# Squares of each sub-layer's result summed over the chunks on VectorE, one product with ones per block of columns

### What does this kernel compute?

```python
# D_MODEL 1024, D_FF 2816; per core 1024 prompt (context) tokens and 512 own latent tokens
# (+ 288 halo latent tokens that layer 1's attention needs)
def _rmsnorm(x, g):
    y = xf * lax.rsqrt(jnp.mean(xf * xf, axis=-1, keepdims=True) + EPS)
    return (y * g).astype(x.dtype)

def _swiglu(h, w_gate, w_up, w_down):
    return (jax.nn.silu(h @ w_gate) * (h @ w_up)) @ w_down

for i in range(2):                      # the same for prompt tokens p and latent tokens s
    h = _rmsnorm(x, g[0]) * (1.0 + sc_m) + sh_m
    m = _fourier_mix(h, w_out) if i == 0 else attention(h) @ w_out
    x = x + gt_m * _rmsnorm(m, g[1])
    f = _rmsnorm(x, g[2]) * (1.0 + sc_f) + sh_f
    x = x + gt_f * _rmsnorm(_swiglu(f, w_gate, w_up, w_down), g[3])
```

### What does the change do?

The square of chunk 0 goes to a float32 buffer acc, one for each block, in the room of the two sg buffers of the FFN's up half. VectorE adds the square of each later chunk to it; the addition of the last one writes the sum in bfloat16 into that chunk's sq buffer, and TensorE makes one product with ones of it. Two stages differ: "p.f" stays as it was, and "s.1" sums chunks 0 to 6 and makes a second product for chunk 7. Waits keep the users of the shared room apart (`free_sum`, and one at the head of `ffn_up` and of the prompt's attention).

```diff
+        acc = [sb("acc%d" % i, O_SG + 2048 * i, (512,), F32) for i in range(2)]
...
+        def summed(stg_):
+
+            return {"p.f": None, "s.1": 6}.get(stg_, 7)
...
             def post_stat(stg_, c, blk):
                 x = (stg_, "post", blk)
                 w = width(stg_[0], blk)
-                b = open_in(post_ring(blk), x) if c == 0 else post_ring(blk).tile(x)
-                pe.wait_ge(*SQ.of(x + (c,)))
-                pe.matmul(b[:, 0:w], lhsT=ones, rhs=sq.tile(x + (c,))[:, 0:w], start=c == 0,
+                first = summed(stg_) or 0
+                if c < first:
+                    return
+                b = open_in(post_ring(blk), x) if c == first else post_ring(blk).tile(x)
+                if c == summed(stg_):
+                    pe.wait_ge(*ACC.of(x + (c,)))
+                else:
+                    pe.wait_ge(*SQ.of(x + (c,)))
+                pe.matmul(b[:, 0:w], lhsT=ones, rhs=sq.tile(x + (c,))[:, 0:w], start=c == first,
                           stop=c == 7).then_inc(*MM.up(("ps",) + x + (c,)))
                 sq.ended(x + (c,), MM, ("ps",) + x + (c,))
...
+            def free_sum(stg_, blk):
+
+                if stg_[2] in "01":
+                    for b in outs_of(stg_):
+                        act.wait_ge(*PROD.of((stg_, NFC - 1, b)))
+                    if stg_ == "p.1" and blk == 0:
+                        act.wait_ge(*ACC.of(("s.a", "post", 0, 7)))
+                if stg_ == "s.a":
+                    for b in range(2):
+                        act.wait_ge(*PROD.of(("p.1", NFC - 1, b)))
+                if stg_ == "p.a" and blk == 1:
+                    act.wait_ge(*OO.of(("p", 3, 7)))
...
             def evac_m(stg_, oc, blk):
...
-                t = sq.take(x)[:, 0:w]
-                ev = sq.before(x)
-                if ev:
-                    act.wait_ge(*ev)
+                if oc == 0 and summed(stg_):
+                    t = acc[blk][:, 0:w]
+                    free_sum(stg_, blk)
+                else:
+                    t = sq.take(x)[:, 0:w]
+                    ev = sq.before(x)
+                    if ev:
+                        act.wait_ge(*ev)
...
+                        if fc == 0 and blk == 0:
+                            last = {"p.0": "s.f", "s.0": "p.0", "p.1": "p.a", "s.1": "p.1"}[stg_]
+                            for b in outs_of(last):
+                                act.wait_ge(*ACC.of((last, "post", b, 7)))
...
+            def add_square(stg_, c, blk):
+                x = (stg_, "post", blk)
+                w = width(stg_[0], blk)
+                last = summed(stg_)
+                if not 0 < c <= last:
+                    return
+                q = sq.tile(x + (c,))[:, 0:w]
+                dve.wait_ge(*SQ.of(x + (c,)))
+                if c > 1:
+                    dve.wait_ge(*ACC.of(x + (c - 1,)))
+                dve.tensor_tensor(out=q if c == last else acc[blk][:, 0:w], in0=acc[blk][:, 0:w], in1=q,
+                                  op=ALU.add).then_inc(*ACC.up(x + (c,)))
+                if c < last:
+                    sq.ended(x + (c,), ACC, x + (c,))
+
             def ffn_down(stg_, step):
                 for dc in range(8):
                     for blk in outs_of(stg_):
+                        add_square(stg_, dc, blk)
                         step()
...
             def project(stg_, step):
                 for oc in range(8):
                     for blk in outs_of(stg_):
+                        if summed(stg_):
+                            add_square(stg_, oc, blk)
                         step()
```

More of the change, by code:

```diff
@@ L80, in before @@
         return sig.of(key)
-SIGS = ("mm", "sq", "hT", "qT", "kT", "sg", "sgd", "kTs", "hp", "bsum", "msb", "lnv", "rstd", "evA", "evD", "prod", "tn", "xup", "bias", "dvec",
+SIGS = ("mm", "sq", "acc", "hT", "qT", "kT", "sg", "sgd", "kTs", "hp", "bsum", "msb", "lnv", "rstd", "evA", "evD", "prod", "tn", "xup", "bias", "dvec",
         "ca", "bbf", "fdc", "dcfix", "pT", "lnr", "rec", "oO", "stg", "xn", "xsq", "xln", "xrs", "xab", "xuv", "xu", "xsc",
@@ L145, in emit @@
         XN, XSQ, XLN, XRS, XAB, XUV, XU, XSC = (sig[n] for n in ("xn", "xsq", "xln", "xrs", "xab", "xuv", "xu", "xsc"))
-        HP = sig["hp"]
+        HP, ACC = sig["hp"], sig["acc"]
         CST, SCT, SGD, KTS, BSUM = sig["cst"], sig["sct"], sig["sgd"], sig["kTs"], sig["bsum"]
@@ L968, in norm @@
                     yield
+            def free_sum(stg_, blk):
[9 more added lines that the diff above has]
+                    act.wait_ge(*OO.of(("p", 3, 7)))
+                    for tc in range(3, 8):
+                        nv = ("v", "p.a", 3, tc)
+                        act.wait_ge(*sig["so_%d" % stg.number(nv)].of(nv))
             def evac_m(stg_, oc, blk):
@@ L1145, in recip @@
                         act.wait_ge(*ev)
+                    else:
+                        act.wait_ge(*ACC.of(("s.0", "post", 0, 7)))
                     act.wait_ge(*MM.of(("pv",) + x))
```

### What did one profiled run look like?

The page is one execution under the profiler, slowest core; times in us unless marked ns, Lnnn a source line. Parts: engine busy times, 40 slices in busy tenths (PEclk is TensorE's granted clock), DMA queues, the critical chain, the costliest instruction groups (busy, mean ns, idle before and its releaser), DMA issues.

```text
span 1350.7 us, 21924 instructions; the slowest of 8 cores (1336.2 to 1350.7 us)
## 1 busy us (share of the span) xinstructions
PE 1230.8 (91%) x7290; PEld 609.9 (45%) x7418; DVE 529.7 (39%) x946; ACT 581.2 (43%) x1070; POOL 146.2 (11%) x265
## 2 busy tenths in 40 slices
PE   2478989999999999999978999998999999999995
PEld 1153435444444445555544554563344444444442
DVE  0477770822210084220174341564666632117203
ACT  2386566631112275112367755664545314234121
POOL 1100600001100101100100000112111000101100
PEclk9789979999999999999989999999999999999997
DMA  8985863367866736754644553555747344847991
GB/s 199 201 176 156 139 165 64 65 105 136 148 112 112 121 63 109 142 106 86 106 109 110 116 129 70 96 94 91 131 78 119 52 75 83 142 91 116 170 229 63
DMA packets 48971, 157.86 MB, mean 117 GB/s; under 512 B 5953, under 2 KB 12129, under 8 KB 48610
## 3 DMA queue, kind: packets, MB, share of 16 engines
q0 software_dynamic: 34752, 124.17, 54.3%
q1 hardware_dynamic: 14114, 32.28, 7.2%
HBM read 265.91 MB, written 14.68 MB: 208 GB/s over the span
## 4 chain that ended last, share of the span: by engine, by line
PE 75%; DVE 7%; issue 6%; DMA 6%; ACT 4%; SPq 0%; DVEq 0%; POOL 0%; ACTq 0%; another core or an unknown queue 0%; POOLq 0%
PE ps L453 33%; PE ps L492 18%; PE ps L517 7%; PE ps L635 5%; DVE tn L1320 3%; DMA Xp<-xT_p 2%; DMA w<-adaW 2%; PE ps L652 2%; PE ps L411 2%; DMA w<-guW 1%; PE ps L588 1%; PE ps L606 1%; PE ps L741 1%; PE ps L692 1%; DVE tn L1338 1%
## 5 line engine op out<-in xcount | busy, mean ns | idle before, releaser
L453 PE MATMUL ps<-hT_p,w 128*128 128x512 bf16 x1367 | 313.5, 379 | 5.5 <-issue 2.4
L453 PEld LDWEIGHTS ps<-hT_p,w 128*128 128x128 bf16 x1408 | 131.8, 98 | 162.6 <-issue 14.0
L981 ACT ACTIVATE sq<-ps 128x512 bf16<-128x512 f32 x112 | 64.0, 571 | 255.0 <-PE ps L492 201.0
L453 PE MATMUL ps<-hT_s,w 128*128 128x512 bf16 (+1 forms) x864 | 164.5, 343 | 5.4 <-ACT hT_s L951 2.9
L492 PE MATMUL ps<-act_p,wd 128*128 128x512 bf16 x689 | 155.7, 379 | 0.9
L1002 ACT ACTIVATE sg<-ps 128x512 f32<-128x512 f32 (+1 forms) x110 | 61.4, 558 | 213.1 <-PE ps L453 213.0
L453 PEld LDWEIGHTS ps<-hT_s,w 128*128 128x128 bf16 x880 | 85.5, 98 | 77.9 <-issue 8.6
L492 PEld LDWEIGHTS ps<-act_p,wd 128*128 128x128 bf16 x704 | 68.6, 98 | 82.1
L1382 DVE TENSOR_TENSOR act_s<-sg,ps 128x512 bf16<-128x512 f32 (+1 forms) x66 | 40.1, 608 | 120.3 <-PE ps L453 119.5
L1192 ACT ACTIVATE pT_s<-ps 128x512 bf16<-128x512 f32 x112 | 63.3, 596 | 54.8 <-DVE ps L1629 34.2
L1320 DVE TENSOR_TENSOR tn<-msb_s,rst 128x512 f32<-128x512 f32 (+1 forms) x48 | 29.1, 607 | 135.4 <-ACT rst L924 135.3
(11 more groups left out here) (161 smaller groups left out, 1675.4 us busy)
## 6 DMA issues: line engine op xcount, KB each, us to landing
w<-guW POOLq DMA_DIRECT2D x77, 512.0 KB, 6.6
w<-adaW POOLq DMA_DIRECT2D x48, 512.0 KB, 9.0
wd<-dW POOLq DMA_DIRECT2D x28, 704.0 KB, 8.2
stage<-xtok_s SPq DMA_DIRECT2D x16, 512.0 KB, 18.9
w<-qkW POOLq DMA_DIRECT2D x16, 512.0 KB, 6.2
bm<-BM POOLq DMA_DIRECT2D x16, 384.0 KB, 8.5
wx<-guW POOLq DMA_DIRECT2D x11, 512.0 KB, 12.8
Xp<-xT_p SPq DMA_DIRECT2D x8, 512.0 KB, 23.8
```

The costliest lines, as they stand in the source:

```text
L453: m = pe.matmul(b[:, 0:w], lhsT=wt[:, half, dc], rhs=hT_t[g, blk][:, dc], start=dc == 0, stop=dc == 7)
L981: act.activation(out=t, in_=psum.tile(n)[:, 0:w], func=AF.Square).then_inc(*SQ.up(x))
```

### How fast was the old version?

| | before |
|---|---|
| time, median of 3 (range) | 1353.04 us (1351.1 to 1354.8) |
| the profiled execution's own time | 1352.29 us |
| its span, slowest core | 1350.7 us (all cores 1336.2 to 1350.7) |
| TensorE busy | 1230.8 us, 91% |
| VectorE busy | 529.7 us, 39% |
| ScalarE busy | 581.2 us, 43% |
| GpSimd busy | 146.2 us, 11% |
| chain of waits that ended last | PE 75%, DVE 7%, issue 6%, DMA 6%, ACT 4% |

### What was predicted before the run?

TensorE, busy 91% of the span, was taken as the bound; 17.0 us of products, less about 0.5 at shifts, 1 for weights and 0.5 elsewhere, gave 15 us less: 1338 us, range 1333.5 to 1345 us.

### Faster or slower?

Run time went down by 1.0%.

The changed kernel took 1338.49 us, the median of 4 runs (1335.47 to 1340.41), against 1353.03 us (1351.1 to 1354.8) for the kernel before on the same chip: a ratio of 0.9895, 95% interval 0.988 to 0.991, 14.5 us less. The profiled execution took 1338.8 us; its slowest core, core 1, has a span of 1337.2 us. In some executions of these kernels the cores of one die or of both show a lower granted clock and the time is up to 15% longer; all times and ratios here leave those out.

What follows compares the result with a forecast made beforehand.

Steps and rivals of the forecast that it cites:

- The price of one product: In TensorE's gapless projections and down halves, each removed product saves 0.22 us (512 columns) or 0.13 us (288), 17.0 us altogether.
- Additions nearly free: On VectorE, 83 additions of about 0.69 us, some 55 us, mostly hide because it is nearly idle in these stages.
- What was given back: Waits reduce the 17.0 us saved: about 0.5 us at ScalarE's shifts, about 1 for latent down weights, 0.5 elsewhere.
- the shifts before the up half of s.1: End of the prompt's last down half: VectorE reaches the inputs of ScalarE's seven shifts after its last addition, costing about 0.5 us.
- the weights of s.0: Latent down half: 7.78 us per chunk, 8.2 us landing, two buffers; 0.35 us less per chunk brings about 1 us DMA wait.
- elsewhere: An allowance of 0.5 us for waits at places other than the last prompt down half's end and the latent down half.
- a group of matmuls of the next stage, 1.8 us or more, stands before it: At block ends, this group precedes the last product, which now comes behind a square and an addition.
- The slower side: ScalarE's squares wait behind VectorE's strictly ordered additions; 1.8 us stalls at 12 block ends make 21 us, 1357 us; slower: chance 0.02.

### Why was the prediction right?

(Stages: p is the prompt, s the latent tokens; f and a are the mixers, 0 and 1 the FFNs of the two layers. A chunk is 128 of the 1,024 channels, a block is 512 or 288 token columns; the product is the matmul of a chunk's squares with the matrix of ones.)

**The main cause.** Each product of the squares with ones cost TensorE 0.216 us at 512 columns, with TensorE busy without gaps, and 83 of 112 such products are gone. The removal alone, with no additions in their stead (which leaves out most of the sum), took 1335.8 us against 1351.4 us, ratio 0.988; the additions alone, with all products kept, took 1351.8 us, ratio 1.000; the change, both, took 1338.5 us against 1353.0 us, ratio 0.9895. So the 14.5 us are TensorE's time for the products, less some waits that the change brought.

**The price of one product.** The prediction took it from the distance between the starts of two matmuls, 0.22 us, and not from the 0.38 us that the profile gives as the length of one. That step carried the sum: 69 products of 0.22 us and 14 of 0.13 us (288 columns) give 17.0 us; the lengths would have given over 30 us. Undisturbed, the stages gave 3.02 us for 14 products three times over and 1.51 us for 7, and 16.5 us in the seven stages that lost products, where each is taken from the run in which nothing else disturbed it (s.f's and p.a's projections from the run without additions, the down halves of s.0 and p.1 from a run in which half of their weights' bytes were left out, and s.0's counted from 62.13 us, its length before on cores that waited for no weights). In the Trainium skill, page "TensorE: Matmul & The Clock Gate", section "Wait — 56ns, not 53.3ns?", 215.7 ns are stated from start to start at 512 columns and full clock: the traces agree, with 0.216 us.

**Additions nearly free.** Right. 53.9 us of VectorE's busy time were added. In medians of one execution each they cost 1.4 us from the first changed stage to the last matmul (additions alone, all products kept) or 1.6 us (changed kernel against the products taken away alone), since VectorE waited for ScalarE's squares ahead of nearly every addition. The Trainium skill, page "VectorE: DVE Perf Modes", section "The TRN2 errata — SBUF-src ops pay a fixed extra latency per instruction", gives 691 ns for such an addition in float32 of 512 elements; the median here is 692 ns, with one input in bfloat16.

**What was given back.** The prediction put it at 2 us: 0.5 at the shifts before the up half of s.1, 1 in the weights of s.0, 0.5 elsewhere. The stages show more of it, in part in other places, 3.4 us from the first changed stage to the last matmul (16.5 us of products, 13.1 us of difference):

- The up half of s.1: 1.05 us, twice the forecast. The mechanism was right (ScalarE's shifts wait for VectorE's scales, which stand behind the last addition). The longer wait itself is 0.67 us, on all 8 cores, and it went away when the additions of p.1 were put behind the scales. The rest lies behind the wait: on the slowest core TensorE's granted clock was 0.50, which is the 1.2 GHz level, for 4 us there, and 0.58 over 3 us in the kernel before. How long these slow matmuls last differs from core to core in both kernels, so this part isn't shown as well as the first.
- The weights of s.0: the waits grew from 0.83 to 1.34 us, mean of 8 cores, which is half of the 1 us forecast. The prediction laid 7.78 us from chunk to chunk beside 8.2 us to landing, but that was the median over all down halves. In this stage the median before was 6.4 us, and only single loads took 8.4 to 9.5 us, on the four cores that already waited. With the products taken away alone the waits stayed at 0.83 us, so it is not shown that the shorter chunks made them grow; with half of the bytes they were gone.
- The weights of p.1: not foreseen, 1.4 us. A chunk lasted 10.1 us and its weights landed in a median of 8.1 us before, which looked like room enough. But the slowest of 48 loads (8 cores) took 9.8 us: they share a queue with the next stage's loads, and the DMA engines were busy for 90% or more of that stretch. With 0.38 us less per chunk the median went to 8.8 us and the slowest load to 11.6 us. With half of these weights' bytes the waits were gone and the stage gained its full 3.02 us.
- The projection of s.f: the step "a group of matmuls of the next stage, 1.8 us or more, stands before it" fails here. It holds for the last block's product; block 0's has only the 288-column group of block 1 before it, about 1.0 us, and waits 0.72 us. The stage loses 0.89 us.
- Against these, the latent queries and keys behind the projection of p.a became 0.35 us shorter (45.95 to 45.60 us). They did so with the additions alone too and not with the products alone away, so this comes with the additions; why is open.

That the whole came out 0.5 us from the forecast is partly luck: the stages of the median core hold 13.1 us, 1.9 less than the 15 forecast, and the rest up to 14.5 us lies in which core is slowest and in stages that the change doesn't touch. Their lengths differ among cores and executions by 2 to 4 us, in the kernel before as well.

**The slower side.** The forecast's strongest way to a slower kernel, a stall of 1.8 us at each end of the 12 blocks, does not exist: with the additions alone the time didn't move, and the two ends that do stall lose 0.9 and 1.05 us.

**Left open.** The up half of p.1 with the latent attention took 213.7 us before and 215.0 us after (medians; single cores 213.1 to 217.5). With the additions alone it took 215.1, with the products alone away 214.1, and in the two experiments that have the changed kernel's code there 214.5 and 214.4 us. So a cost of the additions of some 1 us is possible there, but one execution each doesn't settle it. A third buffer for the down weights was not tried; where the DMA engines are full, as in p.1, nothing here shows that it would help.

### What carries over to other kernels?

Price a matmul that is taken out of a full TensorE by the distance between starts, not by the length in its row, and stage by stage the result holds here to a few hundredths of a microsecond. Moving work to an idle engine cost nothing here within the down halves and projections and showed at two of the stage ends, where one late link reached TensorE: look there for each block's last use, how long the group just ahead of it is, and what stands behind the new instruction in its engine's order. A faster engine also shortens the time that double-buffered loads have: compare the new length of a chunk with the slowest landing in that same stage, not with the median of the kernel, and look whether the DMA engines have gaps there at all.

### What did the runs show of the hardware that was not expected?

Which core is slowest goes in part with TensorE's granted clock in stretches that the change doesn't touch. In the Fourier stage of the latent tokens ahead of all changed code, two cores of the kernel before took 54.7 and 54.6 us, the others 50.3 to 50.9 us. The view by windows of the stretch from 160 to 190 us (TensorE's busy time, granted clock, DMA share, GB/s), core 0, then core 1:

```profile
160.00:190.00 30.00, 26.63 (x167) 0.77 0.74 128
```

```profile
160.00:190.00 30.00, 27.04 (x188) 0.94 0.78 165
```

A granted clock of 0.77 is a mixture of the levels 2.4 and 1.2 GHz. The other slow core, core 5, shows 0.77 as well, and the five others 0.89. The 4 us between such cores are over a quarter of what the whole change brings. The same is seen in small behind the waits of the up half of s.1, in the changed kernel on core 1 (the columns are TensorE's busy time, granted clock, DMA share and GB/s):

```profile
1198.00:1202.00 4.00, 1.54 (x6) 1.00 0.00 0
1202.00:1205.00 3.00, 2.29 (x5) 0.59 0.02 5
1205.00:1209.00 4.00, 4.00 (x10) 0.50 0.00 0
1209.00:1212.00 3.00, 3.00 (x14) 0.94 0.03 3
```

TensorE sat mostly idle from 1198.4 to 1202 us at the full clock, fell to 1.2 GHz as the wait went on, and stayed there for 4 us in which it was fully busy: here the wait cost its own length and then the slow matmuls behind it.
